# Projection blocks of q, k and v inside the loop of the prompt's latent attention, with q and k through scratch in DRAM

## The chip, the cores and the metric

The kernel runs on one core of one Trainium2 chip. The core has five instruction streams, each executed in order: TensorE (PE: matmuls into PSUM, with its weight loads shown as PEld), VectorE (DVE), ScalarE (ACT), GpSimd (POOL) and SyncE (SP), which here issues most DMA transfers. The streams meet only at semaphores. The metric is the device time of one launch in microseconds, the median of several runs; smaller is better.

## The reference

Two layers of a hybrid encoder over 16 meta rows, 512 prompt rows and eight streams of 16 new rows (each with 128 cached rows). One combined projection feeds two mixers; only the projections and the attentions matter for this change:

```python
    hn = rms_norm(h, norm_mix_g)
    z = jnp.einsum("bld,dn->bln", hn, w_in)
    qa, ka, va, cq, dkv, ga, gb = jnp.split(z, IN_SPLITS, axis=-1)
    ...
    k_all = jnp.concatenate([past_ak, ka], axis=1).reshape(b, -1, H_A, 2, HD_A)
    v_all = jnp.concatenate([past_av, va], axis=1)
    ...
    oa = diff_attention(qa, k_all, v_all, q_pos, k_pos, lam, bias_table)
    ...
    ob = mla_attention(q_nope, q_pe, kv_up[..., :NOPE_B], kr_all, kv_up[..., NOPE_B:], q_pos, k_pos)
    ob = jnp.einsum("blc,cd->bld", ob.reshape(b, L, H_B * V_B), w_b_br)
    m = jax.nn.sigmoid(ga) * oa + jax.nn.sigmoid(gb) * ob
    h = h + jnp.einsum("bld,de->ble", m, w_out)
```

The model width is 1024. `qa`, `ka` and `va` are 1024 columns each (8 heads of 128); `ka` and `va` are also results of the kernel, as rows. The differential attention takes two softmax maps a head with a bias and subtracts one from the other. The latent attention (MLA) has 8 heads with 64 + 32 key columns and 64 value columns. Neither attention needs the other, and `qa`, `ka`, `va` need only `hn`. After the mixers comes a feed-forward part with a causal convolution.

## The kernel before

All five streams are written out by hand, and the order on each is the order in the code. A projection works on blocks of 128 output columns over all 656 rows (meta, prompt and new rows as columns, in two halves of 328). Products are kept precise by splitting both sides into a high and a low part, so each of the eight k of a block takes six matmuls of 128 x 328 (`product`, L489, L490, L493). For a block, SP loads 512 KB of weights into one of two slots of `w_raw`, ACT copies the high part (`split`, L1000), DVE takes the difference (L1411), PE multiplies into one of two slots of the PSUM tile `acc`, and ACT or DVE empties the slot.

A layer runs through these stages: norm and the small projections; keys, values and queries of the latent attention; the **prompt's latent attention**; the latent attention of the eight streams and the meta rows (from L719); a short stage that makes `ob` (L778, its last step DVE's L1687, which signals `ob_done`); the **projection of q, k and v**; the differential attention of the new rows (from L818); the differential attention of the prompt; the mixing and output projections; the feed-forward part.

The prompt's latent attention has 32 units, a unit being one head and one tile of 128 queries; unit i of a head (0 to 3) sees 16 meta keys and 128 (i + 1) prompt keys. PE computes scores (L562, into `acc`), DVE takes maxima with the mask (L1479, L1482), ACT the exponentials (L1040), DVE divides by the sum (L1493, L1502), PE turns the probabilities (L573, L575, into `tp`), ACT copies them out (L1048, L1049), PE multiplies with the values (L588, L590, into `tq`), and DVE copies the result to `obT` (L1511). POOL stages the queries and values of each head. A loop body holds two heads; it runs three times and the fourth pair stands behind it.

The projection of q, k and v is 24 blocks in the order of q, k, v. A q block is evacuated by ACT to `qT` (L1208). A k or v block is evacuated to `stage` (L1217), turned by PE in six pieces (L792), copied by ACT to `tok_out` (L1231, L1232), and sent to the results by three transfers that ACT issues (L1235 to L1237). DVE copies k from `stage` to `kT`, POOL copies v from `tok_out` to `v_tok` and `v_meta`. While this stage runs SP has loaded the first cached keys (`k_past`, L417) behind `ob_done`, and then the cached values (`v_past`, L447).

The prompt's differential attention takes its keys, queries and bias from buffers for two heads, which POOL fills: two copies (L1896, L1897) and a DMA for the bias (L1912), for the first two heads after the last output of the new rows.

Of the kernel before, what the change touches and what calls it, by code (L numbers as in the profile page):

```python
# [57 lines left out]
B_Q = B_UQ + H  # L58
B_K = B_Q + KD
B_V = B_K + KD  # L60
B_MIX = B_V + KD
# [31 lines left out]
def build(nc, x_prompt, x_sample, cache_a_k, cache_a_v, cache_b_ckv, cache_b_krope, state_ffn_conv,  # L93
# [6 lines left out]
    with ctx:  # L100
# [17 lines left out]
        def run(start, *what):  # L118

            out = []  # L120
            for name, shape, *dt in what:
# [43 lines left out]
        q_abs, o_lat, ukT, obT, ms, mla_mask = run(  # L165
            R1, ("q_abs", [P, KC, H, P + META]), ("o_lat", [P, KC, H, P + META]),
            ("ukT", [NOPE, H, KV_LORA]), ("obT", [P, H * VB // P, SEQ]), ("ms", [P, 2, PM]), ("mla_mask", [P, PM]))
# [5 lines left out]
        ckv_tok, = run(ZX, ("ckv_tok", [P, len(TILES), KV_LORA + ROPE]))  # L173
# [11 lines left out]
        qT, kT = run(R1, ("qT", [P, KD, T]), ("kT", [P, KD, T]))  # L185
# [5 lines left out]
        stage, tok_out = run(ZW, ("stage", [P, 2, T]), ("tok_out", [P, 2, len(TILES), P]))  # L191

# [4 lines left out]
        assert names["keyT"][0] >= names["tok_out"][1]  # L197
# [3 lines left out]
        ds_, d_bias, d_qs, d_eT, d_ks = run(  # L201
            ZW, ("d_s", [P, 2, 2, PM]), ("d_bias", [P, 2, PM]), ("d_qs", [P, 2, SEQ]),
            ("d_eT", [P, 2, QT + 1, P]), ("d_ks", [P, 2, PM]))
        o_stage, = run(names["d_qs"][0], ("o_stage", [P, 2, SEQ]))
        on_sq, on_rstd, on_t = run(ZW, ("on_sq", [P, H, P + META]), ("on_rstd", [P, H, P + META]),
                                   ("on_t", [P, H, P + META]))

# [16 lines left out]
        line_dram = nc.dram_tensor("bias_line_dram", (H, P, REL), F32, kind="Internal").ap()  # L224
        toeplitz = bass.AP(line_dram.tensor, P - 1, [[P * REL, H], [REL - 1, P], [1, PM]])

        acc = ctx.enter_context(nc.psum_tensor("acc", [P, 2, 2, 512], F32))
        tp = ctx.enter_context(nc.psum_tensor("tp", [P, 2, 512], F32))
        tq = ctx.enter_context(nc.psum_tensor("tq", [P, 2, 512], F32))
        tpt = [x[:, :, :].rearrange("p a (b n) -> p (a b) n", n=P) for x in (tp, tq)]  # L230
# [36 lines left out]
        for kind in ("mla", "diff"):  # L267
# [9 lines left out]
        stage_ready, kv_turned, tok_ready, tok_stored, k_copied, v_copied = (  # L277
            sems(n) for n in ("stage_ready", "kv_turned", "tok_ready", "tok_stored", "k_copied", "v_copied"))
# [36 lines left out]
        OUTPUTS = STREAMS // 2 + 1  # L315

# [4 lines left out]
        def _(e):  # L321
# [30 lines left out]
            with e.Fori(0, DEPTH) as l:  # L352
# [44 lines left out]
                qkv = lambda t: w_in_v[l][:, :, ds(t * P, P)]  # L397
                load(l, B_Q, 0, KD, qkv(0))

# [4 lines left out]
                with e.Fori(0, STREAMS // 4) as i:  # L404
                    for half in range(2):
                        e.wait_ge(cs["out"], l * (STREAMS + 1) + i * (2 * half + 2))
                        e.sem_inc(past_wait, 1)
                        two = slice(2 * half, 2 * half + 2)
                        e.dma_start(c_past[:, two, :], cache_b_ckv[l][ds(i * 4 + 2 * half, 2)].rearrange("s t r -> t s r")).then_inc(cs_loaded[half], 16)
                        e.dma_start(kr_past[:, two, :], cache_b_krope[l][ds(i * 4 + 2 * half, 2)].rearrange("s t r -> t s r")).then_inc(cs_loaded[half], 16)  # L410
                        for k in (2 * half, 2 * half + 1):
                            e.dma_start(c_mn[32 * k + META:32 * k + 2 * META, :], b_ckv_sample[l][ds(i * 4 + k, 1)].rearrange("o t r -> (o t) r")).then_inc(cs_loaded[half], 16)
                load(l, B_Q + 1, 0, KD, qkv(1))
                columns(B_Q, 3 * KD // 2 - 1, lambda t, j: (KD, qkv(t)), first=1)

# [13 lines left out]
                def mix_block(i, j, n):  # L429
                    t = i * 2 + j  # L430
                    nk, src = ((KD, w_in_v[l][:, :, ds(t * P + COL_GA, P)]), (KD, w_in_v[l][:, :, ds(t * P + COL_GB, P)]),
                               (KD, a_br_v[l][:, :, ds(t * P, P)]), (4, b_br_v[l][:, :, ds(t * P, P)]))[n]
                    load(l, B_MIX + 4 * j + n, i * 4, nk, src)

                mix_block(0, 0, 0)

                for j in range(2):
                    e.wait_ge(tok_stored[j], l * (48 * KD) + 48 * KD)
                    e.sem_inc(past_wait, 1)
                    e.wait_ge(v_copied[j], l * (KD // 2) + KD // 2)  # L440
                    e.sem_inc(past_wait, 1)
# [12 lines left out]
                for jn in range(1, 8):  # L454
                    mix_block(0, *divmod(jn, 4))
# [18 lines left out]
        def _(e):  # L474
# [70 lines left out]
            def prompt_attention(kind, l, keys, qs, maps, sc, eT):  # L545
                a = att[kind]

                def scores(i2, u, first=False):
                    hh, i = divmod(u, QT)
                    n = META + P * (i + 1)  # L550
                    step = l * H * QT + i2 * 2 * QT + u
                    if i == 0:
                        e.wait_ge(a["qs"], l * H + i2 * 2 + hh + 1)

                    e.wait_ge(a["max"], l * H * QT if first else step - 1 if maps == 1 or i in (1, 2) else step)
                    e.sem_inc(past_wait, 1)
                    for m in range(maps):
# [1524 lines left out]
```

## Time and profile before

| | |
|---|---|
| time, median of 3 runs | 3345.43 us (3332.53 to 3347.3) |
| span of the profiled execution | 3352.0 us |
| the profiled execution's own time | not given apart from its span |
| mean granted clock of TensorE over the span | 0.854 of full speed |
| PE busy over the span | 2952.4 us, 88% |
| DVE, ACT, POOL busy | 1472.2, 935.4, 252.4 us |
| share of PE in the chain that ended last | 74% |

The span goes from the first to the last instruction of one execution. A share of busy time is a mean over stages that are limited by different things, so the stages are read apart, by windows. The granted clock is the share of TensorE's full clock in a stretch; 1.00 is 2.4 GHz and 0.50 is 1.2 GHz. In a timeline row the bracket tells how long the engine had been idle before that instruction and which engine's work released it.

### The profile page before, as it was taken

The page shows a single profiled execution, that of the slowest core. Times are in us where ns is not written, and L with a number is a line of the kernel's source. Part 1 is how long each engine was busy: PE and PEld are TensorE (multiplying, and loading weights), DVE is VectorE, ACT ScalarE, POOL GpSimd, SP SyncE. Part 2 cuts the span into 40 slices and gives each one's busy share as a digit, 9 for nine tenths or more (in the row PEclk, how much of TensorE's full clock was granted, in tenths as well). Part 3 has the DMA queues.
Part 4 walks back from the last instruction along what each step waited for, and adds up shares of the span by engine and source line. Part 5 has one row for each costly group of instructions (what it writes and reads, how often), then busy time and mean ns, then how long its engine had stood idle before and what let it go on. Part 6 is the DMA issues. An engine that isn't in the chain of part 4 may idle for free.

```text
span 3352.0 us, 53277 instructions
## 1 busy us (share of the span) xinstructions
PE 2952.4 (88%) x17444; PEld 2686.8 (80%) x17444; DVE 1472.2 (44%) x2600; ACT 935.4 (28%) x2018; POOL 252.4 (8%) x694
## 2 busy tenths in 40 slices
PE   3588899977799989999979988998778998999996
PEld 3575589865499989999978656997457998999996
DVE  4364321124443467373756342112344335746465
ACT  2123223224422133221222231232443222312122
POOL 0210100110000011010101011000100000101010
PEclk7797689855599989999989786995558999999998
DMA  9530013420022222222223101233001222222221
GB/s 77 65 65 0 21 44 101 134 62 13 4 64 69 72 61 69 76 75 69 60 62 58 29 1 39 81 111 117 20 10 35 75 69 61 75 69 75 69 68 63
DMA packets 375511, 200.52 MB, mean 60 GB/s; under 512 B 65906, under 2 KB 367588, under 8 KB 375380
## 3 DMA queue, kind: packets, MB, share of 16 engines
q1 hardware_dynamic: 344642, 177.94, 19.0%
q0 software_dynamic: 3712, 7.90, 3.3%
q10 hardware_dynamic: 27026, 13.08, 1.3%
q8 instruction: 65, 1.06, 0.1%
q14 instruction: 66, 0.54, 0.1%
HBM read 180.50 MB, written 18.37 MB: 59 GB/s over the span
## 4 chain that ended last, share of the span: by engine, by line
PE 74%; DVE 8%; ACT 6%; issue 6%; DVEq 3%; another core or an unknown queue 2%; ACTq 1%; DMA 1%; POOL 0%; SPq 0%; POOLq 0%
PE acc L489 19%; PE acc L493 19%; PE acc L490 19%; PE tq L849 1%; ACT d_s L1040 1%; DVE d_s L1479 1%; PE tq L590 1%; PE tp L818 1%; PE tq L747 1%; DVE rstd L1429 1%; DVEq L1480 1%; PE acc L528 1%; PE acc L562 1%; PE acc L531 1%
## 5 line engine op out<-in xcount | busy, mean ns | idle before, releaser
L489 PE MATMUL acc<-hn_hi,w_hi 128*128 128x328 f32 x2848 | 879.4, 315 | 58.4 <-DVE w_lo L1411 58.4
L490 PE MATMUL acc<-hn_lo,w_hi 128*128 128x328 f32 x2848 | 876.0, 313 | 0.0
L493 PE MATMUL acc<-hn_hi,w_lo 128*128 128x328 f32 x2848 | 661.9, 314 | 0.0
L1411 DVE TENSOR_TENSOR w_lo<-w_raw,w_hi 128x1024 fp32r<-128x1024 f32 x298 | 364.5, 1223 | 673.8 <-ACT w_hi L1000 671.2
L489 PEld LDWEIGHTS acc<-hn_hi,w_hi 128*128 128x128 f32 x2848 | 537.5, 189 | 60.3 <-issue 60.1
L1000 ACT ACTIVATE w_hi<-w_raw 128x1024 fp32r<-128x1024 f32 x298 | 315.1, 1059 | 919.0 <-PE acc L493 652.7
L490 PEld LDWEIGHTS acc<-hn_lo,w_hi 128*128 128x128 f32 x2848 | 537.9, 189 | 0.2
L493 PEld LDWEIGHTS acc<-hn_hi,w_lo 128*128 128x128 f32 x2848 | 484.4, 189 | 0.0
L489 PE MATMUL acc<-s_hi,w_hi 128*128 128x328 f32 x704 | 221.2, 320 | 18.6 <-DVE w_lo L1411 14.1
L490 PE MATMUL acc<-s_lo,w_hi 128*128 128x328 f32 x704 | 220.7, 319 | 0.0
L493 PE MATMUL acc<-s_hi,w_lo 128*128 128x328 f32 x704 | 167.2, 320 | 0.0
L1799 DVE TENSOR_TENSOR hT<-acc,hT 128x656 f32 (+1 forms) x64 | 53.8, 841 | 226.3 <-PE acc L493 226.3
L489 PEld LDWEIGHTS acc<-s_hi,w_hi 128*128 128x128 f32 x704 | 136.2, 193 | 20.8 <-issue 20.8
L490 PEld LDWEIGHTS acc<-s_lo,w_hi 128*128 128x128 f32 x704 | 136.4, 194 | 0.0
L1040 ACT ACTIVATE d_s<-d_s,small 128x144 f32<-128x144 f32 (+3 forms) x128 | 72.5, 567 | 188.0 <-DVE small L1482 188.0
L493 PEld LDWEIGHTS acc<-s_hi,w_lo 128*128 128x128 f32 x704 | 122.9, 194 | 0.0
L1493 DVE RECIPROCAL small<-small 128x2 f32<-128x2 f32 (+1 forms) x128 | 21.1, 165 | 227.7 <-ACT o_sq L1061 156.9
L562 PE MATMUL acc<-d_ks,d_qs 64*128 64x144 f32 (+4 forms) x320 | 91.9, 686 | 18.0 <-DVE small L1482 11.4
L2020 POOL COPY st_out<-up 128x2 f32 x88 | 39.5, 449 | 786.8 <-ACTq L1347 786.8
L489 PE MATMUL acc<-m_hi,w_hi 128*128 128x328 f32 x256 | 80.7, 322 | 8.6 <-DVE m_lo L1789 8.6
L1830 DVE SCALAR_TENSOR_TENSOR conv<-up,par,conv 128x672 f32<-128x672 f32 x88 | 81.6, 927 | 14.0 <-issue 12.2
L594 PEld LDWEIGHTS tq<-v_meta,d_eT 16*128 16x128 f32 x128 | 28.9, 279 | 71.9 <-issue 71.4
(317 smaller groups left out, 4634.4 us busy)
## 6 DMA issues: line engine op xcount, KB each, us to landing
w_raw<-in_w_in SPq DMA_DIRECT2D x96, 512.0 KB
w_raw<-in_w_up SPq DMA_DIRECT2D x88, 512.0 KB
w_raw<-in_w_down SPq DMA_DIRECT2D x32, 512.0 KB
out<-tok_out ACTq DMA_DIRECT2D x32, 256.0 KB, 2.3
k_past<-in_cache_a_k SPq DMA_DIRECT2D x16, 512.0 KB, 4.2
v_past<-in_cache_a_v SPq DMA_DIRECT2D x16, 512.0 KB, 3.5
w_raw<-in_w_a_br SPq DMA_DIRECT2D x16, 512.0 KB
w_raw<-in_w_out SPq DMA_DIRECT2D x16, 512.0 KB
```

What stands on the lines that cost most here:

```text
L489: mm(acc[:, slot, c, 0:HALF], w_hi[:, slot, k, :], x_hi[:, k, cols], start=(k == 0), stop=False)
L490: mm(acc[:, slot, c, 0:HALF], w_hi[:, slot, k, :], x_lo[:, k, cols], start=False, stop=False)
L493: last = mm(acc[:, slot, c, 0:HALF], w_lo[:, slot, k, :], x_hi[:, k, cols], start=False, stop=(k == nk - 1))
L528: mm(acc[:, slot, c, 0:HALF], w_hi[:, slot, k, :], x_hi[:, k, cols], start=(k == 0), stop=False)
L531: mm(acc[:, slot, c, 0:HALF], w_lo[:, slot, k, :], x_hi[:, k, cols], start=False, stop=False)
L562: last = mm(acc[:, half, bank + c, 0:hi - lo], qs[rows, hh, P * i:P * (i + 1)], keys(i2 * 2 + hh, hh, rows, lo, hi), start=True, stop=True)
L1000: act(w_hi[:, slot], w_raw[:, slot], ACT.Copy).then_inc(hi_done[slot], 1)
L1040: last = act(sc(u, m)[:, 0:n], sc(u, m)[:, 0:n], ACT.Exp, bias=negmax[:, c:c + 1], accum_out=sums[:, c:c + 1])
L1411: tt(w_lo[:, slot], w_raw[:, slot], w_hi[:, slot].bitcast(F32), ALU.subtract).then_inc(w_split[slot], 1)
L1799: tt(h, accs(s), h, ALU.add).then_inc(acc_free[s], 1)
L1830: stt(c, up[:, x, ag, 1:1 + CW], par[:, ds(f + 2 * FT, 1)], c, ALU.mult, ALU.add)
L2020: copy(sout[:, 0:2, ds(t + ag * FT, 1)].rearrange("p r o -> p (r o)"), up[:, x, ag, PM:PM + 2]).then_inc(st_saved[x], 1)
```

## The change

The 24 blocks are reordered by pairs of heads: two k, two v and two q blocks for heads 2i and 2i + 1. The six blocks of a pair (48 chunks of one k each) are spread over the eight units of that pair in the prompt's latent attention: six chunks between the steps of each unit. The separate projection stage is gone. The small products of the latent attention move out of `acc`, which the projections now keep, into the other four banks of PSUM (`small_ps`, which was `tp` and `tq`). Scores of even units start at column 512 and those of odd units at column 1520 of these banks; the first 16 columns of the latter lie in the bank that the turned probabilities of the meta keys use, so an odd unit's scores also wait until ACT has copied out the unit turned last (`pT`). The tables `TURNED_AT`, `DONE_AT`, `SPLIT_FIRST` and `SPLIT_LAST` say at which unit of a pair a block is turned, evacuated and its successor's weights split.

k and q blocks are stored whole to scratch in DRAM by a DMA on ACT's queue. From there SP loads the meta and new rows (`qN`, `kN`) during the streams' latent attention, and keys, queries and bias of each head of the prompt's differential attention (`head_rows`), the first two heads in the second step of the new rows' attention. v is loaded back from the result `a_v_prompt` (`v_tok`, `v_meta`), behind the first `k_past`. POOL's and DVE's copies of k, q and v are gone; outputs of the differential attention go to `o_tok` where `qT` was.

```diff
+        small_ps = ctx.enter_context(nc.psum_tensor("small_ps", [P, 4, 512], F32))
+        tp, tq = small_ps[:, 0:2, :], small_ps[:, 2:4, :]
...
+        meta_turned, mla_out, sample_turned = (small_ps[:, 2, c:c + P] for c in (64, 192, 320))
+        MLA_S = (512, 4 * 512 - PM)
...
+        TURNED_AT = {2: 0, 3: 1, 4: 2, 6: 3}
+        DONE_AT = {1: 0, 2: 1, 3: 2, 5: 3, 6: 4, 7: 5}
+        SPLIT_FIRST, SPLIT_LAST = {0: 1, 4: 4}, {1: 2, 2: 3, 5: 5, 6: 6}
...
                 past_keys(0)
                 past_keys(1)
-                for j in range(2):
-                    load(l, B_Q + j, 3 * KD // 2 - 1, KD, qkv(3 * KD - 2 + j))
+                e.dma_start(v_meta[:], avp[l, 0:META, :]).then_inc(v_loaded, 16)
+                e.dma_start(v_tok[:], avp[l, META:, :].rearrange("(t p) c -> p t c", p=P)).then_inc(v_loaded, 16)
...
+                    e.dma_start(d_ks[:, hh, :], k_dram[l][ds(i2 * 2 + hh, 1), :, 0:NEW].rearrange("o p n -> (o p) n")).then_inc(qk_loaded[hh], 16)
+                    e.dma_start(d_qs[:, hh, :], q_dram[l][ds(i2 * 2 + hh, 1), :, META:NEW].rearrange("o p n -> (o p) n")).then_inc(qk_loaded[hh], 16)
...
+                    e.dma_start(d_bias[:, hh, :], toeplitz[ds(i2 * 2 + hh, 1)].rearrange("o p n -> (o p) n")).then_inc(bias_loaded[hh], 16)
...
+                    e.wait_ge(a["max"], l * H * QT if first else step - 1)
+                    if u % 2 and not first:
+                        e.wait_ge(a["pT"], step - 1)
...
+                def two_heads(i2, final):
+                    for u in range(2 * QT):
+                        turn(i2, u)
+                        pair_steps(i2, 6 * u, 1)
+                        then = step_after(i2, u, 2, final)
+                        if then:
+                            scores(*then)
+                        pair_steps(i2, 6 * u + 1, 2)
+                        values(i2, u, then)
+                        pair_steps(i2, 6 * u + 3, 1)
+                        if u in TURNED_AT:
+                            tile_turned(i2, u)
+                        pair_steps(i2, 6 * u + 4, 2)
...
-                job(l, B_Q, KD // 2, KD, hn_hi, hn_lo)
...
-                with e.Fori(1, KD) as i:
-                    for j in range(2):
-                        project(l, B_K + j, i, KD, hn_hi, hn_lo)
-                        tile_turned(i - 1 + j, 1 - j)
...
+                        transposed(i2, u)
+                        then = step_after(i2, u, 2, final)
+                        if then:
+                            exps(*then)
+                        if u in TURNED_AT:
+                            tokens(i2, TURNED_AT[u])
+                        if u in SPLIT_FIRST:
+                            split(l, B_QKV + SPLIT_FIRST[u], i2 * (PAIR // 2))
+                        if u in DONE_AT:
+                            r = DONE_AT[u]
+                            staged(i2, r)
+                            if u in SPLIT_LAST:
+                                split(l, B_QKV + SPLIT_LAST[u], i2 * (PAIR // 2))
+                            if r // 2 != 1:
+                                store(i2, r)
...
-                        if biased:
-                            copy(d_ks[:, hh], one(kT[:, ds(i2 * 2 + hh, 1), 0:NEW]))
...
-                            e.dma_start(d_bias[:, hh, :], toeplitz[ds(i2 * 2 + hh, 1)].rearrange("o p n -> (o p) n")).then_inc(bias_loaded[hh], 16)
```

On PE, in the loop of the prompt's latent attention, before, around the fourth unit of a pair: `tp` and `tq` are the PSUM tiles, `mla_p` and `mla_pT` are the signals that the probabilities are divided, and copied out turned.

```order
L573 MATMUL tp<-consts,ms 16x128 [waits mla_p,mla_pT]
L575 MATMUL tp<-consts,ms 128x128 x4
L555 REGISTER_ALU
L562 MATMUL acc<-kbT,mla_qs 128x400 [waits mla_max]
L588 MATMUL tq<-mla_eT,mla_vs 64x128 [waits mla_pT,mla_out_done]
```

The same place after: the turn, one chunk (L544 to L548, a k of a projection block), the odd unit's scores.

```order
L634 MATMUL small_ps<-consts,ms 16x128 [waits tok_ready0,mla_out_done,mla_p,mla_pT]
L636 MATMUL small_ps<-consts,ms 128x128 x4
L544 MATMUL acc<-hn_hi,w_hi 128x328
L545 MATMUL acc<-hn_lo,w_hi 128x328
L544 MATMUL acc<-hn_hi,w_hi 128x328
L545 MATMUL acc<-hn_lo,w_hi 128x328
L548 MATMUL acc<-hn_hi,w_lo 128x328 x2
L617 MATMUL small_ps<-kbT,mla_qs 128x16 [waits mla_max,mla_pT]
L617 ISA
L617 MATMUL small_ps<-kbT,mla_qs 128x256
```

Projection matmuls have moved in between the turn and the scores, and the scores wait for `mla_pT` as well as for the maxima.

On ACT, the same two units before: copies of turned probabilities (L1048, L1049) and exponentials (L1040) alternate.

```order
L1048 ACTIVATE mla_eT<-tp 16x128 [waits mla_turned]
L1049 ACTIVATE mla_eT<-tp 128x384
L1036 REGISTER_ALU
L1040 ACTIVATE ms,small<-ms,small 128x144 [waits mla_max]
L1048 ACTIVATE mla_eT<-tp 16x128 [waits mla_turned]
L1049 ACTIVATE mla_eT<-tp 128x512
```

After, from the transfers of a turned tile (`tok_out_80` is one of the two `tok_out` buffers) to the next copy of turned probabilities:

```order
L1197 ISA [waits tok_ready0]
L1197 DMA out<-tok_out_80 16x128
L1198 ISA
L1198 DMA out<-tok_out_80 128x4x128
L1199 ISA
L1199 DMA out<-tok_out_80 128x128
L1172 ACTIVATE stage<-acc 128x656 [waits block_done0,kv_turned1,qk_stored1]
L1113 ISA
L1116 ACTIVATE w_hi<-w_raw 128x1024 [waits raw_loaded0,block_done0]
L1180 ISA [waits stage_ready1]
L1180 DMA k_dram<-stage 128x656
L1162 ACTIVATE mla_eT<-small_ps 16x128 [waits mla_turned]
```

Between one unit's exponentials and the next unit's copy (L1162) now stand a tile's copies, three transfers, the evacuation of a block, a weight split and a store.

## Rows read from the trace of the kernel before

**Rows 1.** The profile page, section 4: share of the chain by engine.

```profile
PE 74%; DVE 8%; ACT 6%; issue 6%; DVEq 3%; another core or an unknown queue 2%; ACTq 1%; DMA 1%; POOL 0%; SPq 0%; POOLq 0%
```

**Rows 2.** Windows by stage: length, busy us per engine, PEclk, DMA, GB/s.

```profile
272.00:372.00 100.00, 85.97 (x415) 52.99 (x414) 47.33 (x192) 40.30 (x129) 8.03 (x21) 0.81 0.00 1
...
452.00:636.00 184.00, 182.11 (x1237) 180.52 (x1235) 32.68 (x32) 53.55 (x78) 7.54 (x20) 1.00 0.33 95
```

**Rows 3.** Timeline, PE: start us, us, engine line op, tiles, count [idle <-releaser].

```profile
271.30 1.27 PE L562 MATMUL acc<-kbT,mla_qs 96*128 96x144 f32 x3 [1.00 <-DVE q_abs L1644]
...
275.64 0.37 PE L573 MATMUL tp<-consts,ms 128*16 128x128 f32 x1 [0.92 <-DVE ms L1502]
...
372.05 0.45 PE L719 MATMUL tp<-consts,c_past 128*128 128x128 f32 x1 [1.09 <-issue]
...
447.96 0.64 PE L489 MATMUL acc<-hn_hi,w_hi 128*128 128x328 f32 x1
...
634.71 0.30 PE L818 MATMUL tp<-consts,k_past 128*128 128x128 f32 x1 [1.19 <-ACT tok_out L1232]
...
1894.08 0.58 PE L562 MATMUL acc<-kbT,mla_qs 96*128 96x144 f32 x1 [1.00 <-DVE q_abs L1644]
...
1996.93 0.44 PE L719 MATMUL tp<-consts,c_past 128*128 128x128 f32 x1 [1.09 <-issue]
```

**Rows 4.** Timeline, ACT in the q projection.

```profile
499.88 0.72 ACT L1208 ACTIVATE qT<-acc 128x656 f32 x1 [5.56 <-PE acc L493]
...
507.11 0.72 ACT L1208 ACTIVATE qT<-acc 128x656 f32 x1 [5.56 <-PE acc L493]
```

**Rows 5.** Timeline, near the end of the prompt's latent attention.

```profile
366.69 0.28 PE L573 MATMUL tp<-consts,ms 128*16 128x128 f32 x1
...
366.80 0.60 PE L575 MATMUL tp<-consts,ms 128*128 128x128 f32 x4
...
367.69 0.57 ACT L1049 ACTIVATE mla_eT<-tp 128x512 f32<-128x512 f32 x1
...
368.41 0.65 PE L588 MATMUL tq<-mla_eT,mla_vs 16*64 16x128 f32 x2 [1.01 <-ACT mla_eT L1049]
```

**Rows 6.** Timeline, ACT in the k projection.

```profile
545.33 0.72 ACT L1217 ACTIVATE stage<-acc 128x656 f32<-128x656 f32 x1 [2.64 <-PE acc L493]
546.47 0.27 ACT L1231 ACTIVATE tok_out<-tq 16x128 f32<-16x128 f32 x1 [0.42 <-issue]
...
548.13 0.38 ACTq L1236 DMA_DIRECT2D out<-tok_out  x1
...
549.29 1.06 ACT L1000 ACTIVATE w_hi<-w_raw 128x1024 fp32r<-128x1024 f32 x1 [1.98 <-issue]
```

**Rows 7.** Windows of two us at two gaps of PE (FFN).

```profile
1341.00:1343.00 2.00, 2.00 (x8) 2.00 (x9) 1.41 (x2) 0.00 (x0) 0.00 (x0) 0.50 0.51 155
1343.00:1345.00 2.00, 2.00 (x12) 2.00 (x11) 0.00 (x0) 0.00 (x0) 0.00 (x0) 0.71 0.68 200
...
2961.00:2963.00 2.00, 0.07 (x1) 0.00 (x0) 1.63 (x3) 1.30 (x2) 0.00 (x0) 1.00 0.00 0
2963.00:2965.00 2.00, 1.85 (x12) 1.88 (x13) 1.63 (x2) 0.00 (x0) 0.00 (x0) 1.00 0.28 82
```

**Rows 8.** Timeline, DVE at the end of the ob stage.

```profile
449.05 2.29 DVE L1687 TENSOR_TENSOR ob_lo<-obT,ob_hi 128x2048 fp32r<-128x2048 f32 x1
```

**Rows 9.** DMA issues: tiles, queue, count, KB each, us to landing.

```profile
k_past<-in_cache_a_k SPq DMA_DIRECT2D x16, 512.0 KB, 4.2
...
x_rows<-in_x_prompt SPq DMA_DIRECT2D x1, 2048.0 KB, 8.7
```

**Rows 10.** Timeline, DVE at the start of the differential prompt attention.

```profile
725.86 0.29 DVE L1716 COPY oT_new<-tq 128x128 f32<-128x128 f32 x1 [5.10 <-PE tq L883]
...
733.11 0.11 DVE L1469 MEMSET d_bias<- 64x64 f32 x1 [5.80 <-DMA d_bias<-bias_line_dram]
```

**Rows 11.** Waits of PE, 950 to 1185 us (mix): us in total, times, longest.

```profile
PE acc L489 <- DVE m_lo L1789: 4.3, 1, 4.3
```

More of the change, by code:

```diff
@@ L416, in past_keys @@
+                for half in range(2):
+                    e.wait_ge(cs["out"], l * (STREAMS + 1) + 2 * half + 2)
+                    e.sem_inc(past_wait, 1)
+                    latent_rows(1, half)
                 def past_keys(n):
@@ new lines, in scores, with turn @@
+                    last.then_inc(a["scores"], 1)
+                def turn(i2, u):
+                    i = u % QT
+                    step = l * H * QT + i2 * 2 * QT + u
+                    e.wait_ge(a["p"], step + 1)
+                    e.wait_ge(a["pT"], step)
+                    e.wait_ge(a["out_done"], step)
+                    if u % 2 == 0:
+                        e.wait_ge(a["max"], step + 2)
+                    for n, j in ((3, 0), (4, 1), (5, 0), (7, 1)):
+                        if u == n:
+                            e.wait_ge(tok_ready[j], l * KD + i2 * 2 + n // 5 + 1)
+                    e.sem_inc(past_wait, 1)
+                    p = ms[:, u % 2]
+                    mm(meta_turned[0:META, :], p[:, 0:META], ident, is_transpose=True, start=True, stop=True)
+                    for k in range(i + 1):
+                        last = mm(keyed[:, k, :], p[:, META + P * k:META + P * (k + 1)], ident, is_transpose=True, start=True, stop=True)
+                    last.then_inc(a["turned"], 1)
@@ new lines, in values @@
+                def values(i2, u, then):
+                    hh, i = divmod(u, QT)
+                    step = l * H * QT + i2 * 2 * QT + u
+                    if i == 0:
+                        e.wait_ge(a["vs"], l * H + i2 * 2 + hh + 1)
+                    e.wait_ge(a["pT"], step + 1)
+                    if u % 2 and then:
+                        e.wait_ge(a["max"], step + 3)
+                    e.sem_inc(past_wait, 1)
+                    out = mla_out[VB * hh:VB * (hh + 1), :]
+                    mm(out, mla_vs[0:META, hh, 0, :], mla_eT[0:META, u % 2, 0, :], start=True, stop=False)
+                    for k in range(i + 1):
+                        last = mm(out, mla_vs[:, hh, 1 + k, :], mla_eT[:, u % 2, 1 + k, :], start=False, stop=(k == i))
+                    last.then_inc(a["out"], 1)
@@ new lines, in mla_prompt, with diff_prompt, scores @@
+                for u in range(2):
+                    scores(0, u, first=True)
+                with e.Fori(0, H // 2 - 1) as i2:
+                    two_heads(i2, False)
+                two_heads(H // 2 - 1, True)
+            def diff_prompt(l):
+                a, maps = att["diff"], 2
+                def scores(i2, u, first=False):
+                    hh, i = divmod(u, QT)
+                    n = META + P * (i + 1)
+                    step = l * H * QT + i2 * 2 * QT + u
+                    if i == 0:
+                        e.wait_ge(qk_loaded[hh], l * (32 * H // 2) + i2 * 32 + 32)
+                    e.wait_ge(a["max"], l * H * QT if first else step - 1 if i in (1, 2) else step)
@@ L561, in scores @@
                             if lo < hi:
-                                last = mm(acc[:, half, bank + c, 0:hi - lo], qs[rows, hh, P * i:P * (i + 1)],
-                                          keys(i2 * 2 + hh, hh, rows, lo, hi), start=True, stop=True)
+                                last = mm(acc[:, half, bank + c, 0:hi - lo], d_qs[rows, hh, P * i:P * (i + 1)],
+                                          d_ks[rows, hh, lo:hi], start=True, stop=True)
                     last.then_inc(a["scores"], 1)
@@ L1687, in _ @@
                 tt(ob_lo[:, :, META:NEW], obT[:], ob_hi[:, :, META:NEW].bitcast(F32), ALU.subtract).then_inc(ob_done, 1)
-                job(l, B_Q, KD // 2, None)
-                with e.Fori(0, KD // 2) as i:
-                    for j in range(2):
-                        split(l, B_K + j + 1, i)
-                        e.wait_ge(stage_ready[j], l * KD + i + 1)
-                        e.sem_inc(past_wait, 1)
-                        copy(one(kT[:, ds(i * 2 + j, 1), :]), stage[:, j]).then_inc(k_copied[j], 1)
-                job(l, B_V, KD // 2, None)
                 def new_scores(step, nk, bias0):
```

492 lines of the change are left out of this document (270 added, 222 removed).

## The prediction

> **What bounds the kernel now.** I read the chain of waits first: three quarters of the way to the last instruction is PE's own work, most of it in the three projection lines, so a stretch that keeps PE busy at full clock has nothing to give, and one that does not is where time can come from [rows 1]. The windows by stage show both kinds side by side [rows 2]. In the prompt's latent attention PE is busy 86 of 100 us at a granted clock of 0.81, but most of what it is busy with is cheap: at full speed the work of those 100 us is a third of that (below). In the q, k, v projection PE is busy 182 of 184 us at clock 1.00. The change puts the second kind of work into the holes of the first. The starts of PE's stages in the timeline give the lengths [rows 3]: latent prompt attention 372.05 − 271.30 = 100.7 us in layer 0 and 1996.93 − 1894.08 = 102.9 in layer 1, mean 101.8; projection stage 634.71 − 447.96 = 186.7 us, taken the same in layer 1. Together 288.5 us a layer. What matters is how long the merged loop is, and what follows it.
>
> **The work PE must do in the merged loop.** A block of eight k (48 matmuls) takes 507.11 − 499.88 = 7.23 us from one evacuation to the next [rows 4], so 24 blocks are 173.5 us and one chunk (a k, six matmuls) is 0.904 us. A turn or value product of 128 columns starts 0.11 us after the one before (366.69 to 366.80), and its result comes 0.17 us after its columns (0.28 − 0.11) [rows 5]. Scores of a head are 144 + 272 + 400 + 528 = 1344 columns; at 0.11/128 that is 1.16 us. Turns and value products of a head are 14 each (2 + 3 + 4 + 5), 28 × 0.11 = 3.08 us. Eight heads: 33.9 us. Sixteen turns of a k or v tile, six each: 16 × 0.66 = 10.6 us. Sum 218.0 us. Without any wait, 288.5 us would become 218 plus ends.
>
> **The waits it adds.** PE's program is in order, and so is ACT's. What the new order makes late is the odd units' scores: they wait for ACT to have copied out the probabilities turned just before (their first 16 columns lie in that bank), and ACT comes to that copy only behind everything it was given in the step before. That queue, timed from the start of a tile's turn at step 2 of a pair: turn 0.66 + 0.17, a hop of 0.15 (ACT's copy ends 367.69 + 0.57 = 368.26, PE starts at 368.41 [rows 5]); the tile's copies and the three issues of its transfers 549.29 − 546.47 = 2.82, plus 0.1 for a third copy instruction; the evacuation of the finished block 546.47 − 545.33 = 1.14; the weight split 1.06 [rows 6]; the issue of the new store to scratch, half of 549.29 − 548.13, 0.58; the copy of the turned probabilities 368.26 − 367.40 less the hop, 0.71; the hop back 0.15. That is 7.54 us. PE meanwhile has the turn 0.66, two chunks 1.81, the turn of five tiles 0.55 and one chunk 0.90: 3.92. It stands for 3.6 us. Step 6 has the same queue: 3.6. Behind the turn at step 4 there is no evacuation and no store and the copy is half as long: 0.98 + 2.92 + 1.06 + 0.43 + 0.15 = 5.54 against 3.70, 1.8 us. Step 3 has no odd scores behind it, and before its value products PE has two more chunks: nothing. Per pair of heads 9.0 us, four pairs 36.0, less 3.6 at the end (no next scores), plus 1.7 there because the last value products wait instead: 34 us a layer. Behind PE's standing queue nobody who is on the path: DVE and the weight loads are ahead.
>
> **The clock.** These gaps are of the size after which the trace shows the clock halved. In projection stretches there are six gaps of 2.1 to 2.3 us. After five the clock was 0.50 for about 3.3 us (1341 to 1343 at 0.50, half of the next two us too); after one, with PE busy 0.07 of two us, it stayed at 1.00 [rows 7], the first of the six and that one. A fall costs half of 3.3 us, 1.65 us. The gaps here are 3.6 and 1.8 us, eleven in a layer, and one fall at the start: 12 × 0.9 × 1.65 = 17.8 us. The bounds are 0 (none falls) and what the clock of 0.81 gives in rival D.
>
> The first maxima and exponentials before the first turn, 275.64 − 271.30 = 4.3 us [rows 3], stay. Loop: 218.0 + 34 + 4.3 + 17.8 = 274.1 us, 172.3 more than the stage it replaces; 1 us for ACT's last evacuation and store at its end.
>
> **What goes.** After the loop the projection stage is only the wait for k_past. Its load waits for ob_done: 449.05 + 2.29 = 451.34 [rows 8], its transfers take 4.2 us [rows 9], with two hops the new keys start at about 456.0 instead of 634.71: 8.0 us are left of 186.7, −178.7. The loads of k_past were covered by projections; now they stand open, and that is in the 8.0.
>
> **What the new rows' attention pays.** Behind k_past (two of 512 KB) the SP queue now has v_tok of 2 MB and then v_past, 3.6 MB in all. The 2048 KB of x_rows took 8.7 us [rows 9], 235 KB per us, so the last lands 15 us after 451.3, at about 467; the first value products of that stage would be due about 11 us after its start, 467. Exposed between −1 (ACT's key copy no longer behind two tiles' copies) and 6 us; with half of one clock fall for its cold start I take 2.5.
>
> **What the prompt's differential attention gains.** Now DVE, done with the last new output at 725.86 + 0.29 and a weight pass behind it, stands 5.80 us for d_bias [rows 10]; in that time POOL copies keys and queries and only then issues the transfer. With loads two streams into the stage before, that start is bound by the last output and the scores alone. −5 us, between −6 and 0 (if the loads are stuck behind v_past). POOL's copies for later heads were hidden: −1 for the ports, 0 to −3.
>
> **Code of the loops.** PE's body goes from 66 to 380 matmuls. The mix stage of the kernel before has a body of 336 matmuls, and over several turns of it, 235 us, PE's only wait is 4.3 us for DVE's m_lo [rows 11]: a jump back over so long a body costs nothing that can be seen. The Trainium skill, Runtime: NRT & Kernel Launch, section Instruction fetch mechanics, says otherwise: a taken branch whose target is outside the fetched window stalls the engine until the page comes. By the trace this term is 0; by the rule it is rival E.
>
> **Sum.** Per layer 172.3 + 1 − 178.7 + 2.5 − 5 − 1 = −8.9 us, two layers −17.8. The page gives the profiled execution's span, 3352.0 us, 6.6 above the median of the three times, 0.2%; the change is in stretches of that span and I take it from the median: 3345.4 − 17.8 = 3327.6, say **3328 us**.
>
> **Rivals.**
> A. ACT is fast enough, or PE has enough to do, and there are neither stands nor falls: −34 − 17.8 a layer, 3328 − 104 = 3224 us. For it: ACT is busy 53 of 184 us in the projection and 40 of 100 in the attention [rows 2]. Against it: it is not the sum but the queue within one step. 0.12. If half of the stands go, 3276.
> B. The stands are there but the clock holds, as after the one gap of six: −16.5 a layer, 3295 us. 0.15.
> C. The hand-over costs more: v_tok's 2 MB before v_past, and cold stages after it, 10 us a layer more: 3348 us, no change. For it: nothing covers the transfers there now. 0.10.
> D. **Slower.** The clock does not recover between the stands: the merged loop has the mixture of small products and stands that held the old stage at 0.81 [rows 2]. At 0.81 the loop is 218/0.81 + 34 + 4.3 = 307 us, 33 a layer more: 3394 us. It decides from a loop longer than 283 us, that is a mean clock over PE's 218 us below 0.89 (218/0.89 + 38.3 = 283). Against it: the projection stage holds 1.00 with sixteen tile turns in it. 0.12.
> E. The loops' jumps cost fetches: two taken jumps a layer in PE's loop; the price is bounded by 0 and by the longest PE wait in the mix stage, 4.3 us [rows 11], if that hid one. At 4.3: 17 us, 3345, no change. 0.03.
>
> **How the numbers follow.** The forecast has 0.48; its own range is 3310 to 3346 (stands of 30 to 40 us a layer, seven to all twelve falls, the hand-over's ends). What a measurement can tell from no change is 0.5%, 16.7 us: faster is below 3328.7, slower above 3362. Faster: 0.26 of the forecast's 0.48, with A and B 0.53. Same: 0.22, C 0.09 and E 0.03, 0.34. Slower: D 0.12 and the end of C 0.01, 0.13. The range for 8 in 10 leaves out A without stands and most of D: 3256 to 3368.
>
> **What would show it.** The time from the first scores to the first latent turn should be 274 us (range 262 to 286), with eleven PE waits a layer named after ACT's copy of the turned probabilities, at odd scores, two of three 3 to 4 us long and one near 2. The windows of two us behind them should show clock 0.50. From there to the new keys 84 us (76 of the latent stage and 8). The first maxima of the differential attention should follow the last new output within 3 us. Wrong would be: no such waits (A), a clock near 0.9 to 1.0 over the loop with them (B), long waits of PE for v_past (C), a granted clock of the loop near 0.8 (D), or idle PE at the loop's two jumps with nothing named (E).

## The result

The changed kernel takes 3363.06 us (median of 9 runs, 3352.62 to 3373.53); the kernel before, run beside it, 3345.43 (9 runs, 3332.53 to 3351.57). The ratio is 1.0054, with a 95% interval of 1.0036 to 1.0072: a little slower, by about what a measurement can tell. 3328 us, a small gain, was forecast, and the range went up to 3368. The profiled execution spans 3361.0 us.

PE's starts in the timeline after answer to [rows 3]: first scores, first turn of the latent attention of the streams, first keys of the new rows, and the first two again in layer 1.

```profile
272.45 0.58 PE L617 MATMUL small_ps<-kbT,mla_qs 96*128 96x144 f32 x1 [1.00 <-DVE q_abs L1815]
...
562.79 0.38 PE L861 MATMUL small_ps<-consts,c_past 128*128 128x128 f32 x2
...
645.69 0.66 PE L937 MATMUL small_ps<-consts,k_past 128*128 128x128 f32 x2 [7.25 <-DMA k_past<-in_cache_a_k]
...
1893.12 0.58 PE L617 MATMUL small_ps<-kbT,mla_qs 96*128 96x144 f32 x1 [1.00 <-DVE q_abs L1815]
...
2193.47 0.38 PE L861 MATMUL small_ps<-consts,c_past 128*128 128x128 f32 x2
```

The merged loop is 562.79 − 272.45 = 290.3 us in layer 0 and 300.4 in layer 1; 274.1 was forecast. The rest came out as said or better: from there to the new keys 82.9 us in layer 0 (84 forecast), of which PE stands 7.25 us for k_past. From the new keys to the first projection of the mix stage it is 297.4 us against 305.5 before (layer 1: 297.3 against 302.9). So the loss is all in the loop: 16 and 26 us above the forecast, 42 together, less about 8 elsewhere, on 3328: 3362.

The windows of the two loops (layer 0, layer 1), to be read against [rows 2]:

```profile
273.00:562.00 289.00, 262.25 (x1675) 231.06 (x1674) 76.11 (x216) 95.04 (x224) 9.05 (x26) 0.99 0.26 78
1894.00:2193.00 299.00, 271.49 (x1674) 238.99 (x1675) 76.10 (x216) 95.02 (x224) 8.96 (x26) 0.95 0.25 76
```

PE is busy 262 of 289 us in layer 0 at a clock of 0.99. The prediction had 218 us of work there. And PE's largest wait in layer 0 (the view of waits: us in total, times, longest):

```profile
PE small_ps L617 <- issue: 23.5, 11, 2.8
```

Eleven stands (stretches in which PE does nothing) at the odd units' scores, as forecast, 23.5 us instead of 34. The view puts them down to "issue", but the copy that releases them has ended only 0.1 us before. One of the longer ones, with ACT's queue ahead of it, in the timeline:

```profile
371.72 0.27 PE L660 MATMUL small_ps<-consts,stage 128*16 128x128 f32 x1
...
372.75 0.27 ACT L1192 ACTIVATE tok_out<-small_ps 16x128 f32<-16x128 f32 x1 [3.51 <-PE small_ps L663]
...
373.94 0.34 ACTq L1197 DMA_DIRECT2D out<-tok_out  x1
...
375.63 0.72 ACT L1172 ACTIVATE stage<-acc 128x656 f32<-128x656 f32 x1 [1.98 <-issue]
376.68 1.06 ACT L1116 ACTIVATE w_hi<-w_raw 128x1024 fp32r<-128x1024 f32 x1 [0.34 <-issue]
377.06 0.34 ACTq L1180 DMA_DIRECT2D k_dram<-stage  x1
...
377.80 0.57 ACT L1163 ACTIVATE mla_eT<-small_ps 128x512 f32<-128x512 f32 x1
...
378.47 0.36 PE L617 MATMUL small_ps<-kbT,mla_qs 96*128 x2 [2.68 <-issue]
```

The tile's turn (L660) starts at 371.72, its copies at 372.75, the three transfers at 373.94, the block's evacuation at 375.63, the weight split at 376.68; the store (L1180) is issued while the split runs and costs nothing, and only then come the turned probabilities (L1163, to 378.37) and the scores: 6.75 us where the prediction had 7.54.

What had not been seen is in the value sums. PE and its weight loads around one of them (a sum of one product of the 16 meta rows and two of 128 rows):

```profile
361.95 0.46 PE L548 MATMUL acc<-hn_hi,w_lo 128*128 128x328 f32 x2
362.34 0.19 PEld L649 LDWEIGHTS small_ps<-mla_eT,mla_vs 16*64 16x64 f32 x2 [0.20 <-issue]
362.34 0.43 PE L649 MATMUL small_ps<-mla_eT,mla_vs 16*64 16x128 f32 x2
362.70 0.41 PEld L651 LDWEIGHTS small_ps<-mla_eT,mla_vs 128*64 128x64 f32 x4 [0.17 <-issue]
362.70 0.65 PE L651 MATMUL small_ps<-mla_eT,mla_vs 128*64 128x128 f32 x4
363.28 0.19 PEld L544 LDWEIGHTS acc<-hn_hi,w_hi 128*128 128x128 f32 x1 [0.17 <-issue]
363.28 0.42 PE L544 MATMUL acc<-hn_hi,w_hi 128*128 128x328 f32 x1
```

Each product in the code is two records (x2, and x4 for two), so a product of 128 columns takes 0.21 us where a turn takes 0.11. And the weight loads stand three times for nothing that the profile names: 0.20 before the meta product (weights of 16 by 64), 0.17 before the products of 128 by 64, 0.17 before the projection's 128 by 128 again.

The clock is another matter than forecast too. The same stand of 2.68 us in layer 0 (at 450.03) and in layer 1 (at 2073.93), windows of 12 us up to it and from it on, layer 0 first:

```profile
440.00:452.00 12.00, 9.32 (x64) 8.37 (x64) 2.63 (x8) 3.87 (x10) 0.00 (x0) 1.00 0.25 84
452.00:464.00 12.00, 12.00 (x80) 10.43 (x80) 1.94 (x7) 3.40 (x11) 0.63 (x2) 1.00 0.25 72
```

```profile
2062.00:2074.00 12.00, 9.32 (x66) 8.42 (x64) 1.57 (x6) 4.46 (x11) 0.00 (x0) 0.98 0.30 93
2074.00:2086.00 12.00, 12.00 (x61) 10.67 (x61) 2.45 (x9) 1.76 (x6) 0.63 (x2) 0.74 0.23 64
```

In layer 0 none of the eleven stands was followed by a lower clock; in layer 1 five were (0.74 to 0.86 over the 12 us behind them), one of them a stand of only 1.4 us (at 2017.56). It is not the length of the stand alone that decides.

At the start of the differential attention DVE no longer waits for the bias (last new output, weight pass behind it, the mask's memset at once; before it stood 5.80 us, [rows 10]):

```profile
736.26 0.29 DVE L1878 COPY oT_new<-small_ps 128x128 f32<-128x128 f32 x1 [5.09 <-PE small_ps L1000]
...
737.66 0.11 DVE L1668 MEMSET d_bias<- 64x64 f32 x1
```

### The profile page after: what moved, and what is told of

Same layout as the page of the kernel before. It is cut to its first block, busy times and chain, and to the rows that moved or that the text cites. A ratio compares the mean times of both kernels' runs of the same rounds, so it can differ in the third digit from the quotient of the medians.

```text
span 3361.0 us, 53049 instructions
## 1 busy us (share of the span) xinstructions
PE 2931.4 (87%) x17476; PEld 2675.7 (80%) x17476; DVE 1456.2 (43%) x2584; ACT 936.3 (28%) x2050; POOL 213.4 (6%) x614
## 4 chain that ended last, share of the span: by engine, by line
PE 75%; DVE 7%; issue 7%; ACT 5%; DVEq 3%; another core or an unknown queue 2%; ACTq 1%; DMA 0%; SPq 0%
PE acc L544 19%; PE acc L548 19%; PE acc L545 19%; PE small_ps L617 2%; PE small_ps L968 1%; ACT d_s L1236 1%; DVE d_s L1677 1%; PE small_ps L651 1%; DVE rstd L1577 1%; PE small_ps L889 1%; PE small_ps L975 1%; PE acc L583 1%; PE small_ps L649 1%; PE small_ps L888 1%
## 5 line engine op out<-in xcount | busy, mean ns | idle before, releaser
L544 PE MATMUL acc<-hn_hi,w_hi 128*128 128x328 f32 x2848 | 911.8, 327 | 59.3 <-DVE w_lo L1559 59.3
L548 PE MATMUL acc<-hn_hi,w_lo 128*128 128x328 f32 x2848 | 664.8, 315 | 0.0
L544 PEld LDWEIGHTS acc<-hn_hi,w_hi 128*128 128x128 f32 x2848 | 540.4, 190 | 78.8 <-issue 76.1
L548 PEld LDWEIGHTS acc<-hn_hi,w_lo 128*128 128x128 f32 x2848 | 487.3, 190 | 0.0
L544 PE MATMUL acc<-s_hi,w_hi 128*128 128x328 f32 x704 | 220.3, 319 | 18.6 <-DVE w_lo L1559 14.0
L548 PE MATMUL acc<-s_hi,w_lo 128*128 128x328 f32 x704 | 166.7, 319 | 0.0
L544 PEld LDWEIGHTS acc<-s_hi,w_hi 128*128 128x128 f32 x704 | 135.4, 192 | 20.8 <-issue 20.8
L548 PEld LDWEIGHTS acc<-s_hi,w_lo 128*128 128x128 f32 x704 | 122.6, 193 | 0.0
L617 PE MATMUL small_ps<-kbT,mla_qs 96*128 (+3 forms) x192 | 59.2, 417 | 49.8 <-issue 47.8
L737 PEld LDWEIGHTS small_ps<-v_meta,d_eT 16*128 16x128 f32 x128 | 27.8, 268 | 75.4 <-issue 74.9
L544 PE MATMUL acc<-m_hi,w_hi 128*128 128x328 f32 x256 | 80.1, 319 | 8.6 <-DVE m_lo L1951 8.6
```

What stands on the lines that cost most here:

```text
L544: mm(acc[:, slot, c, 0:HALF], w_hi[:, slot, k, :], x_hi[:, k, cols], start=(k == 0), stop=False)
L548: last = mm(acc[:, slot, c, 0:HALF], w_lo[:, slot, k, :], x_hi[:, k, cols], start=False, stop=(k == nk - 1))
L617: last = mm(small_cols[:, base + lo:base + hi], mla_qs[0:NOPE + ROPE, hh, P * i:P * (i + 1)], one(kbT[0:NOPE + ROPE, ds(i2 * 2 + hh, 1), l ...
```

## The experiments

In all of them the loop is timed from the first scores to the first turn of the streams' latent attention, per layer.

**1. ACT's order (act_order).** The next copy of turned probabilities is put ahead of the evacuation, split and store; at step 4 the split goes ahead of the tile's copies. `done_at` holds the former body of `if u in DONE_AT`, and DVE's part of the two late splits moves along (neither is shown):

```diff
+        LATE = (2, 6)
...
                         transposed(i2, u)
+                        if u - 1 in LATE:
+                            done_at(u - 1)
                         then = step_after(i2, u, 2, final)
                         if then:
                             exps(*then)
-                        if u in TURNED_AT:
-                            tokens(i2, TURNED_AT[u])
                         if u in SPLIT_FIRST:
                             split(l, B_QKV + SPLIT_FIRST[u], i2 * (PAIR // 2))
+                        if u in TURNED_AT:
+                            tokens(i2, TURNED_AT[u])
+                        if u in DONE_AT and u not in LATE:
+                            done_at(u)
```

> Only the order on ACT (and DVE's place for two weight splits) is changed: the next copy of turned probabilities stands ahead of the evacuation, split and store of the block, and the split at step 4 ahead of the tile's copies. If the eleven stands of PE at the odd scores (23.5 us in layer 0, 24.3 in layer 1) come from ACT's queue, what is left of that queue between a tile's turn and the scores is the hop 0.98, copies and transfers 2.7, the copy of the probabilities 0.75 and a hop 0.1, 4.6 us against PE's 3.9: under 0.8 us each, at most 8 us a layer, loops of about 275 and 284 us instead of 290.3 and 300.4, and 3325 to 3335 us instead of 3363. If they come from something else (PE's own fetching of instructions, the wait for the maxima) they stay at 23 to 24 us and the time at 3363.

3318.2 us, ratio to before 0.9897 (0.9872 to 0.9923): faster than the kernel before and the changed one. PE's wait at the odd scores in layer 0, and the windows of both loops:

```profile
PE small_ps L618 <- issue: 4.6, 11, 0.6
```

```profile
272.00:541.00 269.00, 262.02 (x1675) 230.87 (x1675) 76.39 (x216) 94.95 (x224) 8.84 (x24) 0.99 0.28 84
1878.00:2148.00 270.00, 263.01 (x1677) 231.86 (x1678) 76.38 (x216) 94.95 (x224) 9.16 (x25) 0.98 0.28 84
```

The stands were ACT's queue. Loops of 270.1 and 270.7 us, less than the 275 and 284 expected: 4.6 us of stands are left where up to 8 were allowed for, and without long stands the clock holds in layer 1 as well (0.98 against 0.95).

**2. The transfers alone to SP (sp_dmas).** Order on ACT as in the changed kernel; the three transfers of a tile and the store move to SP's queue between the weight loads.

```diff
-                    e.dma_start(outs_v[l][:, ds(h, 1), :].rearrange("p o e -> p (o e)"), tok_out[j][:, 1 + QT, :]).then_inc(tok_stored[j], 16)
...
+                def pair_traffic(i, final):
+                    for what in "3 S0 4 S1 T0 5 T1 6 T2 7 T3 S4 8 S5".split():
```

> The changed kernel with its order on ACT as it is, but the transfers of turned tiles and the stores of k and q issued by SP. The three issues are 1.7 us of ACT's 6.75 us between a tile's turn and the odd scores; without them 5.05 against PE's 3.9, about 1 us at steps 2 and 6 and nothing at step 4: 7 to 9 us of stands a layer instead of 23.5, loops of 272 to 276 us, and the clock at 0.98 if only gaps of two us and more bring it down.

One run: 3316.2 us, loops of 268.7 and 269.1 us; seven stands in layer 0, 3.7 us together, clock 0.98 in both layers. Half the queue was enough; the expectation left too much of it. Its "gaps of two us and more" is not a bound that the runs bear out: in the changed kernel a fall follows the stand of 1.4 us at 2017.56.

**3. Both (both).** The order of act_order, and the transfers and stores on SP as in sp_dmas.

> The order of act_order, and the three transfers of a turned tile and the store of k and q are issued by SP instead of ACT. If the stands are ACT's queue, none of them is left (under 2 us a layer), the loops are 264 to 268 us in both layers, and layer 1, where the granted clock was 0.95 with the stands, is at 0.98 or more like layer 0: 3305 to 3315 us. If the clock of layer 1 falls for another reason it stays near 0.95 and the loop of layer 1 is 8 to 10 us longer than that of layer 0. If the slowness were in the hand-over after the loop, the time would stay above 3345.

3301.4 us, ratio 0.9853 (0.9830 to 0.9876). Loops of 265.5 and 265.8 us:

```profile
273.00:537.00 264.00, 261.23 (x1674) 230.66 (x1674) 76.41 (x216) 95.04 (x224) 8.95 (x26) 0.98 0.29 86
1866.00:2131.00 265.00, 262.24 (x1678) 231.69 (x1677) 76.37 (x216) 95.03 (x224) 9.52 (x27) 0.98 0.29 85
```

No stand is left at the scores, the clock is alike, and PE is busy 261 of 264 us: this is now PE's own work. From the first scores to the first latent turn, less the 2.3 us that PE waits ahead of the first turn, it is some 263 us in layer 0, where the prediction had 218. The scores are a part of it. Scores of one piece (400 columns) and of two (16 and 512 columns), each with the second projection product behind it:

```profile
507.64 0.83 PE L645 MATMUL small_ps<-kbT,mla_qs 96*128 96x400 f32 x2
...
508.46 0.31 PE L573 MATMUL acc<-hn_lo,w_hi 128*128 128x328 f32 x1
```

```profile
482.48 1.32 PE L645 MATMUL small_ps<-kbT,mla_qs 96*128 96x16 f32 x4
...
483.79 0.31 PE L573 MATMUL acc<-hn_lo,w_hi 128*128 128x328 f32 x1
```

Less 0.15 us for the one projection product in between, 400 columns take 0.67 us and 528 take 1.16. Two passes at a product's 0.21 us per 128 columns would be 0.67 and 0.88.

**4. Value products left out, with the stands in (no_meta, one_value).**

```diff
-                    mm(out, mla_vs[0:META, hh, 0, :], mla_eT[0:META, u % 2, 0, :], start=True, stop=False)
```

> The changed kernel without the product of the 16 meta rows in each of the 32 value sums of a layer (this part of the computation is left out; everything else is kept). Three prices for such a product: 0.11 us, as the prediction took it from a turn of the same width: loops 3.5 us shorter. Two passes of 0.11 us: 7 us shorter. Two passes and a stand of the weight loads on either side of it because its weights have another shape (16 by 64), together 0.36 us from its start to that of the next product: 11.5 us shorter or a little more, 278.8 us for layer 0.

> The changed kernel with only the last of the 2 to 5 products in each value sum (the others are left out of the computation): ten products of a head gone, four meta ones and six of 128 rows. At 0.11 us each, the prediction's price, the loop is 8.8 us shorter. At the trace's 0.36 and 0.22 us it is (4 x 0.36 + 6 x 0.22) x 8 = 22 us shorter, 268 us in layer 0. The stands at the odd scores are not touched by either.

no_meta: one run of 3355.6 us, loops of 290.6 and 290.7 us. Read alone it says nothing, since the clock differs from that of the changed kernel's layer 0:

```profile
273.00:562.00 289.00, 262.23 (x1610) 235.03 (x1609) 76.16 (x216) 95.08 (x224) 8.80 (x26) 0.94 0.26 78
1897.00:2187.00 290.00, 263.27 (x1615) 236.28 (x1614) 76.13 (x216) 95.08 (x224) 9.57 (x29) 0.94 0.26 78
```

At 0.94 against 0.99 the clock hides what was taken away. one_value: 3342.1 us, loops of 281.4 and 278.8 us, clock 0.93 and 0.94, for the same reason 9 and 22 us below the changed kernel's two. Neither could settle the price; the comparison had to be made where the clock doesn't move.

**5. The same on a quiet clock (both_no_meta).**

> As both (loops 265.5 and 265.8 us, no stands, clock 0.98), without the product of the 16 meta rows in the 32 value sums of a layer (left out of the computation), so that no fall of the clock blurs it. The price of such a product: 0.11 us as in the prediction: loops of 262 us. Two passes of 0.107 us: 6.8 us shorter, 258.7. Two passes and the stand of the weight load that follows it, 0.36 us from start to start: 11.4 us shorter, 254.

3285.6 us in one run, loops of 253.7 and 254.5 us, 11.8 and 11.3 below both, at the same clock:

```profile
272.00:525.00 253.00, 250.24 (x1615) 225.31 (x1614) 76.33 (x216) 94.96 (x224) 9.27 (x27) 0.99 0.30 89
1857.00:2111.00 254.00, 251.24 (x1614) 226.24 (x1615) 76.32 (x216) 94.96 (x224) 9.47 (x27) 0.98 0.30 89
```

So a meta product costs 0.36 us: two passes and a stand, more than three times the 0.11 of the prediction.

**6. The shape of the weights (wide16, wide).** Both heads' values as one weight tile of 128 columns, half of the result not read; in wide the meta rows are padded with zeros to 128 as well.

```diff
-                    out = mla_out[VB * hh:VB * (hh + 1), :]
-                    mm(out, mla_vs[0:META, hh, 0, :], mla_eT[0:META, u % 2, 0, :], start=True, stop=False)
+                    out = mla_out
+                    mm(out, mla_vs[:, 0, :], mla_eT[:, u % 2, 0, :], start=True, stop=False)
                     for k in range(i + 1):
-                        last = mm(out, mla_vs[:, hh, 1 + k, :], mla_eT[:, u % 2, 1 + k, :], start=False, stop=(k == i))
+                        last = mm(out, mla_vs[:, 1 + k, :], mla_eT[:, u % 2, 1 + k, :], start=False, stop=(k == i))
```

> As both, but the value products take both heads' values as one weight tile of 128 rows by 128 columns, of which half the result is not read; the meta product stays at 16 rows, by 128 columns. If the weight loads stand wherever the shape of the weights changes, in rows or columns, the change between value and projection products loses its stand of about 0.11 to 0.25 us and the loops are 3 to 6 us shorter, 260 to 262 us. If only a change of the rows makes the stand, or the semaphore wait ahead of the products, they stay at 265.5 us.

> As wide16, with the meta rows padded with zeros to 128, so that every value product has weights of 128 by 128 like the projection's. If the shape makes the stands, the 0.5 us a unit that value sums take beyond their passes (32 units) go: 14 to 17 us a layer, loops of 249 to 252 us, and 3270 to 3278 us against 3301 of both. If the semaphore wait, or the change between the two kinds of product, makes them, the loops stay at 264 to 266 us and the time at 3298 to 3304.

wide16: one run of 3305.5 us, loops of 264.6 and 263.9 us, only 1 to 2 us shorter. Its value sum (one meta product, three of 128 rows):

```profile
362.06 0.29 PEld L677 LDWEIGHTS small_ps<-mla_eT,mla_vs 16*128 16x128 f32 x2 [0.20 <-issue]
362.06 0.48 PE L677 MATMUL small_ps<-mla_eT,mla_vs 16*128 16x128 f32 x2
362.47 0.74 PEld L679 LDWEIGHTS small_ps<-mla_eT,mla_vs 128*128 128x128 f32 x6
362.47 0.94 PE L679 MATMUL small_ps<-mla_eT,mla_vs 128*128 128x128 f32 x6
363.13 0.19 PEld L572 LDWEIGHTS acc<-hn_hi,w_hi 128*128 128x128 f32 x1
```

The stand ahead of the projection's weights is gone (363.13 has none), but the meta product now holds 0.41 us from start to start instead of 0.36, which takes half of that back.

wide: 3274.7 us, ratio 0.9780 (0.9730 to 0.9830), loops of 251.1 and 251.9 us. A sum of four products there:

```profile
357.29 0.34 PEld L677 LDWEIGHTS small_ps<-mla_eT,mla_vs 128*128 128x128 f32 x2
357.44 0.38 PE L677 MATMUL small_ps<-mla_eT,mla_vs 128*128 128x128 f32 x2
357.56 0.75 PEld L679 LDWEIGHTS small_ps<-mla_eT,mla_vs 128*128 128x128 f32 x6
357.66 0.83 PE L679 MATMUL small_ps<-mla_eT,mla_vs 128*128 128x128 f32 x6
358.23 0.19 PEld L572 LDWEIGHTS acc<-hn_hi,w_hi 128*128 128x128 f32 x1
358.25 0.40 PE L572 MATMUL acc<-hn_hi,w_hi 128*128 128x328 f32 x1
```

No stand, and 357.44 to 358.25, 0.81 us for eight records. The loops' windows:

```profile
272.00:522.00 250.00, 247.19 (x1675) 233.81 (x1675) 75.75 (x216) 94.83 (x224) 9.02 (x24) 0.98 0.31 91
1851.00:2102.00 251.00, 248.22 (x1678) 234.84 (x1678) 75.76 (x216) 94.82 (x224) 9.38 (x26) 0.98 0.30 90
```

14 us of PE's work a layer were stands at changes of the weights' shape: 12 to 13 by the 16 rows of the meta product (wide16 to wide), 1 to 2 by the 64 columns. The Trainium skill (TensorEngine Tiling (Array Packing), section Tiling Modes, Key Properties) states that changing the tiling mode drains TensorE. The stands of 0.17 to 0.20 us at these changes fit that, if a product with smaller weights counts as another mode; that it does is not shown here. Not every change stands: the turns' weights of 128 by 16 and the scores' of 96 by 128 have no stand on entry in these rows.

**7. k_past without ob_done (wide_k).** SP's wait for `ob_done` ahead of `past_keys(0)` is taken out; its wait for `ob_new` stays.

> As wide, and SP no longer waits for ob_done before it loads k_past, only for ob_new (PE still waits for ob_done). The load then starts ahead of DVE's last pass of 2.29 us, and PE's open wait for k_past, 7.2 us in the changed kernel, falls to 4.5 to 5.5 us: 4 to 5 us less than wide in all. If the transfers are slower then (they meet nothing else) or the wait is set by something else, nothing.

3270.5 us, ratio to before 0.9758 (0.9710 to 0.9807), the lowest median; 4 us below wide, where the two ranges of runs overlap (3268.3 to 3272.8, 3270.2 to 3282.1). The wait itself, 7.2 us in the changed kernel, is plainly shorter, as expected:

```profile
PE small_ps L963 <- DMA k_past<-in_cache_a_k: 5.2, 1, 5.2
```

**8. The wide products without the merge (before_wide).** The value products of wide in the kernel before.

> The kernel before (projection stage apart) with the padded value products of wide, 128 by 128 weights. Its latent attention keeps PE at work 84.7 of 100.7 us in layer 0, so if the stands of the weight loads are the products' own they go here too: 14 to 17 us of PE's work a layer. The attention there also has to wait for ACT's copies (11 us a layer), so 10 to 16 us of 100.7 should be gained, 20 to 32 us in all, a ratio of 0.990 to 0.994; the merge would then be worth what lies between this and wide, 42 to 54 us. If PE's stands in the old loop are hidden under the waits for ACT, the ratio is 0.998 to 1.000 and padding pays only in the merged loop.

3334.1 us, ratio 0.9945 (0.9926 to 0.9964). From the first scores (272.75) to the first latent turn (363.87) the attention of layer 0 takes 91.1 us instead of 100.7, 9.6 shorter, and that of layer 1 91.1 instead of 102.9, 11.8 shorter: the low end of what was expected, and the ratio lies just above the 0.990 to 0.994 given. PE now waits for ACT more than before (14.7 us for 10.5), and for POOL, which stages both heads' values at the end of a pair in this version (us in total, times, longest).

```profile
PE tq L588 <- ACT mla_eT L1049: 14.7, 24, 1.7
PE tq L588 <- POOLq L1920: 3.4, 3, 1.1
```

The clock moved too. The window of this stage in layer 0, to be read against [rows 2]:

```profile
273.00:363.00 90.00, 69.82 (x416) 52.01 (x416) 46.35 (x192) 40.19 (x129) 8.25 (x21) 0.93 0.00 0
```

PE is busy 69.8 us instead of 86.0, at 0.93 instead of 0.81, so how much of the gain is the stands and how much the clock is not shown. The merge with ACT's queue in order (wide) is then worth 3334.1 − 3274.7 = 59 us over the same products unmerged; the kernel before measured 3351.1 and 3352.4 beside the two.

## Why the prediction was wrong

It forecast a gain of 0.5% and got a loss of 0.5%; by its own steps:

- **The work PE must do in the merged loop: the step that failed.** "At full speed the work of those 100 us is a third of that." In the merged loop it is some 80: 263 (both) less 173.5 of blocks and 9.2 of tile turns. The window row had pointed there, 85.97 busy of 100, if partly at the lower clock [rows 2]; the prediction set it aside for a price per product taken from a turn. The row beside the turn contradicts that price: the one meta product is "x2" [rows 5]. The terms, with what they measured: the 112 value products 12.3 us; two passes of 0.107 make 24.0, and the stands 14 to 16 more (experiment 6). The scores 9.3 us; 10752 columns at two passes are 18, and PE's rows show about 0.3 us more where a score is made in two pieces (16 units; read from rows, no run takes it away). The start of the loop at a clock of 0.50 costs about 3, an estimate from the some 6 us that PE works at it. Together some 43 of the 45 us a layer between 218 and 263. The 100 us of the old stage had 14 us of idle time, not 65: both, without stands, is 22 us shorter in layer 0 than the two stages apart (287.5 us), and whether the 8 beyond the idle time are the clock (0.81 against 0.98) is not shown.
- **The stands at odd scores.** Place, number and cause right (experiments 1 to 3), size 23.5 for 34: the store is issued beside the split, and the hand-overs were taken a little long.
- **The clock.** 17.8 us were taken for 12 falls; there were none in layer 0 beyond the start and five in layer 1. The price of a fall was about right: layer 1's loop is 10 us longer, with 0.8 us more of stands, so some 1.8 us a fall (an estimate) against 1.65. The count was wrong. That long stands bring the clock down is what act_order, sp_dmas and both say (0.98 to 0.99 in each layer), against 0.93 to 0.95 in five of the six loops with them (the changed kernel, no_meta, one_value); the sixth, layer 0 of the changed kernel, held 0.99 with all eleven, so which stand does it is open.
- **What goes, and the hand-over.** 82.9 and 83.8 us for 84. v_past was not late: from the first new keys to the last new output it is 90.6 us against 91.2 before (725.86 − 634.71), 0.6 shorter instead of 2.5 longer.
- **The differential attention.** From the last new output to the first projection of the mix stage 206.8 us in both layers against 214.3 and 211.8: 7.5 and 5.0 us shorter, for 6.
- **Code of the loops.** Nothing: PE's waits in the loop of both are the 1.0 us ahead of the first scores and 2.3 us ahead of the first turn. The fetch stall of the Trainium skill (Runtime: NRT & Kernel Launch, Instruction fetch mechanics) does not show in a body of 380 matmuls.
- **Rivals.** The time ended on D's side, not by D's mechanism: the loop was longer than its threshold of 283 us at a clock of 0.99, which D excluded. What A assumed, no stands and no falls, came about once ACT's queue was put in order (both): 3301 us against its 3224, the difference being in the main the same mis-sized work. B's clock held in layer 0 alone; C's dearer hand-over and E's jumps did not show.

## What to carry to other kernels

Before work is moved into a stage's holes, the holes are what PE's own rows leave free: a stage busy 86 of 100 us gave 22 here, not the 65 that the price of its products promised. Price a product from a row of that product, with its count: one f32 product is two records, a turn one. A small loss may hide a good change behind one queue: here the order of five items on ACT made the difference between 1.005 and 0.990.

## What the runs showed of the hardware

- A change of the weights' shape between products (128 by 128 to 16 by 64, to 128 by 64, and back) makes the next weight load stand 0.17 to 0.20 us; padding the meta product's weights from 16 to 128 rows and all value weights from 64 to 128 columns made 32 value sums 14 us shorter though it moves more weights. Turns with weights of 128 by 16 and scores with 96 by 128 show no such stand on entry.
- Of eleven stands of 1.4 to 3.4 us in a loop, five were followed by a lower granted clock in one layer and none in the other of the same execution; stands of 0.3 to 0.6 us (act_order, sp_dmas) never were.
